# The last 256 columns of the residual seeded into the PSUM bank where the held products add to it

## The chip, the cores and the metric

One Trainium2 chip, all 8 of its cores, one launch of one program. The metric is the device time of the slowest core in microseconds (us), the median of the runs shown. Five cores work on real tokens (four on 128 prompt tokens each, one on the 64 tokens of the sample); the other three run the same program on zeros, so all eight take nearly the same time.

## What is computed

One step of a two-layer encoder in fp32. Each layer is a token mixer (a Mamba-2 state-space mixer in layer 0, a spatial gating MLP in layer 1) and then a squared-ReLU MLP of 4096 hidden units, and each of these four sub-layers ends in the same way, with a residual and a LayerNorm over the 1024 columns:

```python
x = layer_norm(DN_ALPHA * x + mix, ln1_g[i], ln1_b[i])
x = layer_norm(DN_ALPHA * x + sq_relu_ffn(x, ffn_w1[i], ffn_w2[i]), ln2_g[i], ln2_b[i])
...
def layer_norm(x, g, b):
    mu = jnp.mean(xf, axis=-1, keepdims=True)
    var = jnp.mean(jnp.square(xf - mu), axis=-1, keepdims=True)
    return ((xf - mu) * lax.rsqrt(var + LN_EPS) * g + b).astype(x.dtype)
```

So there are four LayerNorms; the code numbers them n = 0 to 3. What is changed lies around them.

## The kernel before

**Units and products.** The weights come as 240 units of 128x1024 values (512 KB each), through a ring of 27 places that SyncE's queue fills. ScalarE rounds each unit to its high part (`weight_hi`, L939), VectorE subtracts that from the unit for the low part (`weight_lo`, L1160; three units go to GpSimd, `POOL_RESTS`: the second unit behind each of n = 0, 1 and 2). TensorE multiplies three times per unit and half of 512 columns, high by high, low by high and high by low ("hh lh hl", L587). Each engine works through an order written out by hand: `weights.upto(u)` at a place of ScalarE's or VectorE's program means "split everything up to unit u here". Only six high parts fit, so ScalarE's unit u waits until unit u-6 is done (`unit_done`).

**The end of a sub-layer.** `last_units` (L618) holds the last four units of the sub-layer back (`held`): TensorE first gives the left 512 columns of all four their products (into `bank`, counted by `half_done`), then columns 512 to 767 (into `bank + 1`, columns 0 to 255, the second `half_done`), then columns 768 to 1023 (L629, 12 products of 256 columns each for either). The last ones go to a bank of their own, `apart_bank(n)` (bank 6 for n = 0, else 1), with start=True, so that the bank holds the held units' share alone; the share of the earlier units lies in `bank + 1`, columns 256 to 511.

**LayerNorm on VectorE** (`layer_norm`, L1367). It first splits two more units than the sub-layer has (`weights.upto(last + 2)`), then computes `residual(0)` (L1379: r = alpha x + PSUM, 512 columns), two `bn_stats` of 256 columns (L1384), `residual(1)` (512 columns, of which the last 256 lack the held units' share), a third `bn_stats`. Behind the last product stand the addition of the separate bank (L1393), the fourth `bn_stats` of r and `bn_aggr` (L1397). ScalarE takes the root (`deviation`, L1077), VectorE the reciprocal (L1416), and then r is centred and multiplied by the gain (`centre`, L1410), and scaled and shifted (`finish`, L1424) chunk by chunk; gain and shift are read from PSUM.

**What TensorE does meanwhile.** `norm_rows` (L799) spreads two gain rows (banks 2, 3) and two shift rows (banks 4, 5 for n = 0, else 6, 7) over the partitions, each a product of 512 columns (L797), counted by `norm_gain` and `norm_shift`; VectorE's first `finish` waits for `norm_shift`. Behind them come further rows that nobody reads, which only keep TensorE busy: `WARM_NORM` = 7 of them for n = 0 and 2, two fewer for n = 1, none for n = 3. For n = 1, `spread_bias(0)` follows with two rows into banks 0 and 1, behind a wait for the last addition. Then `turn_normed` (L816) transposes the first finished chunk of 128 columns, ScalarE rounds it (`round_normed`, L1085), and the first unit of the next sub-layer begins (`normed_units`, L595: units 0 and 1 with parts hh and hl, then units 2 and 3 with hh, and so on). ScalarE's order here is unit last+3, the root, unit last+4, the chunks. Nothing follows n = 3 but the output.

Of the kernel before, what the change touches and what calls it, by code (L numbers as in the profile page):

```python
# [7 lines left out]
ALU = mybir.AluOpType  # L8
ACT = mybir.ActivationFunctionType
# [5 lines left out]
D = 1024  # L15
KT = D // P
# [7 lines left out]
GROUPS, HPG, HD, NST = 8, 4, 64, 128  # L24
HEADS = GROUPS * HPG
DI = HEADS * HD
GW = HPG * HD
# [5 lines left out]
ALPHA = (2 * 2) ** 0.25  # L33
EPS = 1e-5
BANK = 512
# [3 lines left out]
UNIT = 1024  # L39
# [8 lines left out]
UNITS = U_FFN1 + 64  # L48
# [5 lines left out]
SLOTS = 6  # L54
LEAD = 4
MID = 4
WARM_START, WARM_NORM = 14, 7


def held(n):  # L60

    return 4
# [17 lines left out]
def rest_split(S, u):  # L80

    if u in POOL_RESTS:
        return S["w_lo_pool"], POOL_RESTS.index(u) + 1
    return S["w_lo"], u + 1 - sum(v < u for v in POOL_RESTS)


class Semaphores:
# [5 lines left out]
        dec_exp cb_done cbm_ready m_ready state_done hst_decayed hst_ready hf_decayed hf_ready hf_out0 hf_out1  # L93
        y_done y_off y_diag y_ready tail_out xtok_in
        gated squared rms_shifted rms_inverted normed y_turned yt_hi yt_lo
        res_ready stats stats_aggr ln_shifted ln_rstd ln_scaled xn_ready x_turned_ln xt_hi xt_lo
        hid_relu hid_turned hid_hi hid_sq hid_lo
        v_gelu v_stat v_aggr v_shifted v_rstd v_scaled v_ready v_out
        spatial_done u_gelu uv_ready uv_turned uv_hi uv_lo
# [170 lines left out]
def bank_cols(h):  # L270
    return slice(BANK * h, BANK * (h + 1))
# [8 lines left out]
    return next(c for c, (a, b) in enumerate(CHUNKS) if a <= k < b)  # L280


def apart_bank(n):

    return 1 if n else 6


def turn_bank(n, c):

    return ((4, 5, 2, 6, 3) if n else (6, 7, 2, 4, 3))[c]  # L290
# [203 lines left out]
def tensor_program(pe, m, A):  # L494
    S = m.sem
    mm = pe.matmul
# [76 lines left out]
    def tokens_unit(u, k, kn, hi, lo, bank, halves=(0, 1), add=False, hi_ready=None, lo_ready=None, parts="hh lh hl"):  # L573

        last = None
        for part in parts.split():
            x, w = lo if part == "lh" else hi, m.low(u) if part == "hl" else m.high(u)
            if part == "hh":
                pe.wait_ge(S["w_hi"], u + 1)
                if hi_ready:  # L580
                    pe.wait_ge(*hi_ready)
            elif part == "hl":
                pe.wait_ge(*rest_split(S, u))
            elif lo_ready:
                pe.wait_ge(*lo_ready)
            for h in halves:
                last = mm(m.ps[:, bank + h, :], x, w[:, bank_cols(h)], start=k == 0 and part == "hh" and not add,  # L587
                          stop=k == kn - 1 and part == "hl")
        return last

    def unit_done(last):

        last.then_inc(S["unit_done"], 1)
# [23 lines left out]

    def last_units(n, u0, kn, tile, bank):  # L618

        def columns(k, part, at, out, first):  # L620

            i, u = tile(k), u0 + k
            if part == "hh":
                pe.wait_ge(S["w_hi"], u + 1)
            elif part == "hl":
                pe.wait_ge(*rest_split(S, u))
            x = m.kl[:, i] if part == "lh" else m.kh[:, i]
            w = m.low(u) if part == "hl" else m.high(u)
            return mm(out, x, w[:, at], start=first and k == kn - held(n) and part == "hh",  # L629
                      stop=k == kn - 1 and part == "hl")  # L630

        held_units = range(kn - held(n), kn)
        for k in held_units:
            i = tile(k)
            last = tokens_unit(u0 + k, k, kn, m.kh[:, i], m.kl[:, i], bank, (0,))
        last.then_inc(S["half_done"], 1)
        for k in held_units:
            for part in "hh lh hl".split():
                last = columns(k, part, slice(BANK, BANK + GW), m.ps[:, bank + 1, 0:GW], False)
        last.then_inc(S["half_done"], 1)  # L640
        if n == 0:
            pe.wait_ge(S["hf_ready"], GROUPS)
        for k in held_units:
            for part in "hh lh hl".split():
                last = columns(k, part, slice(BANK + GW, UNIT), m.ps[:, apart_bank(n), 0:GW], True)
            unit_done(last)

    def keep_warm(bank, n):
# [130 lines left out]
    for h in range(2):  # L779
        pe.wait_ge(S["out_evac"], GO * GROUPS - 1 + h)  # L780
        last = tokens_unit(U_OUT, 0, 16, m.kh[:, 0], m.kl[:, 0], 0, (h,))
# [9 lines left out]
    out_units(range(7, 16 - held(0)))  # L791
    pe.wait_ge(S["yt_lo"], 16)
    last_units(0, U_OUT, 16, lambda k: k, 0)

    def row(bank, r, alone=True):

        return mm(m.ps[:, bank, :], m.sel[0:ROWS_K, r:r + 1].to_broadcast([ROWS_K, P]), m.rows[0:ROWS_K, :], start=True, stop=alone)  # L797

    def norm_rows(n, warm):  # L799

        first = R_NORM + 4 * n
        for h in range(2):
            last = row(2 + h, first + h)
        last.then_inc(S["norm_gain"], 1)
        for h in range(2):
            last = row((6 if n else 4) + h, first + 2 + h)
        last.then_inc(S["norm_shift"], 1)
        for _ in range(warm):
            row(0 if n else 7, first)

    def turn_normed(n, c):

        pe.wait_ge(S["xn_ready"], len(CHUNKS) * n + c + 1)
        a, b = CHUNKS[c]
        for k in range(a, b):
            last = pe.transpose(m.ps[:, turn_bank(n, c), (k - a) * P:(k - a + 1) * P], m.xn[:, k * P:(k + 1) * P], m.ident[:, :])  # L816
        last.then_inc(S["x_turned_ln"], 1)
# [41 lines left out]
    def spread_bias(h, first):  # L859

        for b in range(2):
            row(2 * h + b, first + b, alone=False)

    norm_rows(1, WARM_NORM - 2)
    pe.wait_ge(S["res_ready"], 3 * 2)
    spread_bias(0, R_BIAS + 4)
    for h in range(2):
        if h == 1:
# [63 lines left out]
def scalar_program(act, m, A):  # L932
    S = m.sem
    f = act.activation
# [7 lines left out]
    weights = Splitter(weight_hi)  # L942
# [90 lines left out]
    for g in range(1, GROUPS):  # L1033
        n = 4 * g
# [35 lines left out]
    def load_root():  # L1070

        f(m.spare[:, :], m.eps[:, :], ACT.Sqrt)

    def deviation(n):

        act.wait_ge(S["stats_aggr"], n + 1)
        f(m.dev[:, :], m.mv2[:, 1:2], ACT.Sqrt, bias=m.eps[:, :]).then_inc(S["ln_shifted"], 1)  # L1077

    def round_normed(n, last):
        weights.upto(last + LEAD - 1)  # L1080
        deviation(n)
        weights.upto(last + LEAD)
        for c, (a, b) in enumerate(CHUNKS):
            act.wait_ge(S["x_turned_ln"], len(CHUNKS) * n + c + 1)
            f(m.nh[:, a:b].rearrange("p k t -> p (k t)"), m.ps[:, turn_bank(n, c), 0:(b - a) * P], ACT.Copy  # L1085
              ).then_inc(S["xt_hi"], 1)
        weights.upto(last + LEAD + 1)
# [59 lines left out]
    ffn(1, U_FFN1)  # L1147
    weights.upto(UNITS - 1)
    deviation(3)


def vector_program(dve, m, A):
    S = m.sem
    tt, ts, stt, cp = dve.tensor_tensor, dve.tensor_scalar, dve.scalar_tensor_tensor, dve.tensor_copy
# [7 lines left out]
    weights = Splitter(weight_lo)  # L1162
# [157 lines left out]
    for g in range(1, GROUPS):  # L1320
        u, n = GU * g, 4 * g
# [44 lines left out]

    def layer_norm(n, last, bank):  # L1367

        weights.upto(min(last + 2, UNITS - 1))
        if n == 0:  # L1370
            dve.wait_ge(S["xtok_in"], 16)
            x = m.xtok
        else:
            x = m.xn
        def residual(h):

            at = bank_cols(h)
            dve.wait_ge(S["half_done"], 2 * n + h + 1)
            stt(m.r[:, at], x[:, at], ALPHA, m.ps[:, bank + h, :], ALU.mult, ALU.add).then_inc(S["res_ready"], 1)  # L1379
            dve.wait_ge(S["res_ready"], 3 * n + h + 1)  # L1380

        def statistics(q):

            dve.bn_stats(m.st[:, q], m.r[:, q * GW:(q + 1) * GW]).then_inc(S["stats"], 1)  # L1384
# [4 lines left out]
        residual(1)  # L1389
        statistics(2)  # L1390
        dve.wait_ge(S["unit_done"], last + 1)
        at = slice(D - GW, D)
        tt(m.r[:, at], m.r[:, at], m.ps[:, apart_bank(n), 0:GW], ALU.add).then_inc(S["res_ready"], 1)  # L1393
        dve.wait_ge(S["res_ready"], 3 * n + 3)
        statistics(3)
        dve.wait_ge(S["stats"], 4 * n + 4)
        dve.bn_aggr(m.mv2[:, :], m.st[:, :, :].rearrange("p a b -> p (a b)")).then_inc(S["stats_aggr"], 1)  # L1397
        dve.wait_ge(S["stats_aggr"], n + 1)
# [3 lines left out]
        def within(spread_rows, a, b):  # L1402

            h = a * P // BANK
            return spread_rows[:, h, a * P - h * BANK:b * P - h * BANK]

        def centre(a, b):

            at = slice(a * P, b * P)
            stt(m.r[:, at], m.r[:, at], m.mv2[:, 0:1], within(gain, a, b), ALU.subtract, ALU.mult  # L1410
                ).then_inc(S["ln_scaled"], 1)

# [80 lines left out]
    for q in range(4):  # L1493
        weights.upto(U_U + q + LEAD)
        at = bank_cols(q)
        stt(m.v[:, at], m.v[:, at], m.vmean[:, 0:1], m.ps[:, 4 + q, :], ALU.subtract, ALU.mult).then_inc(S["v_scaled"], 1)
    dve.wait_ge(S["v_rstd"], 1)
    for q in range(4):
        weights.upto(U_U + 4 + q + LEAD)
        at = bank_cols(q)  # L1500
# [11 lines left out]
    for h in range(2):  # L1512
        last = U_U + 8 * h + 7
# [14 lines left out]
def encoder_program(nc, A):  # L1528
    with ExitStack() as ctx:
        m = Memory(nc, ctx)  # L1530
        block = ctx.enter_context(nc.Block())

        @block.sync
        def _(eng):
            sync_program(eng, m, A)

        @block.gpsimd
        def _(eng):
            pool_program(eng, m, A)

        @block.scalar
        def _(eng):
            scalar_program(eng, m, A)

        @block.tensor
        def _(eng):
            tensor_program(eng, m, A)

        @block.vector
        def _(eng):  # L1550
            vector_program(eng, m, A)
# [116 lines left out]
```

## Time and profile before

| | |
|---|---|
| runs shown | 532.99, 534.16, 563.37 us; median 534.16 us |
| the profiled execution | 533.05 us, span 531.3 us on its slowest core (core 4), 1.75 us around it |
| spans of the eight cores | 529.7 to 531.3 us |
| TensorE / VectorE / ScalarE / GpSimd busy | 98% / 88% / 70% / 22% |
| granted TensorE clock, mean | 0.997 |

The span runs from a core's first to its last instruction. Matmuls are pipelined, so the start-to-start distance, not the length of a record, tells how fast they pass. In rows of the timeline, "x11" merges eleven records of one kind, and what stands in brackets is the idle time ahead of the group and what ended it; no brackets means that the engine did not stand idle. All views are of core 4.

### The profile page before, as it was taken

The page shows a single profiled execution, that of the slowest core. Times are in us where ns is not written, and L with a number is a line of the kernel's source. Part 1 is how long each engine was busy: PE and PEld are TensorE (multiplying, and loading weights), DVE is VectorE, ACT ScalarE, POOL GpSimd, SP SyncE. Part 2 cuts the span into 40 slices and gives each one's busy share as a digit, 9 for nine tenths or more (in the row PEclk, how much of TensorE's full clock was granted, in tenths as well). Part 3 has the DMA queues.
Part 4 walks back from the last instruction along what each step waited for, and adds up shares of the span by engine and source line. Part 5 has one row for each costly group of instructions (what it writes and reads, how often), then busy time and mean ns, then how long its engine had stood idle before and what let it go on. Part 6 is the DMA issues. An engine that isn't in the chain of part 4 may idle for free.

```text
span 531.3 us, 7517 instructions; the slowest of 8 cores (529.7 to 531.3 us)
## 1 busy us (share of the span) xinstructions
PE 518.1 (98%) x2615; PEld 435.6 (82%) x2615; DVE 465.6 (88%) x679; ACT 370.7 (70%) x501; POOL 116.9 (22%) x144
## 2 busy tenths in 40 slices
PE   8999999999999999999999999999999999999995
PEld 7788889898989898877788888888778888888884
DVE  4698969797979797999999897989999899989796
ACT  5595656565656565776599788839767839979780
POOL 1084643434343434223140000020100020000000
PEclk9999999999999999999999999999999999999998
DMA  8799934343434443499999999999999999999911
GB/s 246 201 315 334 349 138 133 126 134 124 136 122 124 136 140 119 127 299 334 342 312 333 347 331 312 348 338 309 343 334 311 332 342 336 323 336 341 318 60 39
DMA packets 38612, 133.18 MB, mean 251 GB/s; under 512 B 5248, under 2 KB 5760, under 8 KB 38512
## 3 DMA queue, kind: packets, MB, share of 16 engines
q1 hardware_dynamic: 37696, 130.04, 75.3%
q0 software_dynamic: 880, 2.67, 1.9%
q8 instruction: 21, 0.34, 0.3%
q14 instruction: 15, 0.12, 0.1%
HBM read 130.55 MB, written 2.15 MB: 250 GB/s over the span
## 4 chain that ended last, share of the span: by engine, by line
PE 79%; DVE 13%; DMA 3%; SPq 2%; issue 2%; POOL 1%; ACT 0%; DVEq 0%; ACTq 0%; POOLq 0%
PE ps L587 40%; PE ps L511 20%; DVE wlow L1160 7%; PE ps L569 3%; DMA mask<-mask 3%; PE ps L553 2%; PE ps L629 2%; PE ps L734 2%; DVE acc L1206 2%; PE ps L797 2%; PE ps L827 1%; PE ps L711 1%; PE ps L747 1%; POOL mv L428 1%; DVE wider_low L1160 1%
## 5 line engine op out<-in xcount | busy, mean ns | idle before, releaser
L1160 DVE TENSOR_TENSOR wlow<-wraw,wh 128x1024 fp32r<-128x1024 f32 x188 | 220.8, 1227 | 6.3 <-ACT wh L939 6.2
L939 ACT ACTIVATE wh<-wraw 128x1024 fp32r<-128x1024 f32 x190 | 191.6, 1064 | 16.5 <-PE ps L629 7.8
L511 PE MATMUL ps<-xs,wh 128*128 128x512 f32 x384 | 94.0, 394 | 0.0
L511 PEld LDWEIGHTS ps<-xs,wh 128*128 128x128 f32 x384 | 71.2, 188 | 15.2 <-DVE xs L1166 0.2
L1206 DVE SCALAR_TENSOR_TENSOR acc<-raw,conv_w,acc 128x512 f32<-128x512 f32 (+1 forms) x96 | 62.9, 656 | 3.0 <-ACT acc L969 0.4
L587 PE MATMUL ps<-wh,nh 128*128 128x512 f32 x192 | 60.3, 397 | 0.8 <-ACT nh L1085 0.8
L587 PE MATMUL ps<-wh,nl 128*128 128x512 f32 x192 | 59.0, 391 | 0.0
L1160 DVE TENSOR_TENSOR wider_low<-wider,wh 128x1024 fp32r<-128x1024 f32 x48 | 56.4, 1222 | 2.3 <-ACT wh L939 2.1
L587 PE MATMUL ps<-wh,kh 128*128 128x512 f32 x176 | 56.4, 393 | 0.0
L587 PE MATMUL ps<-wh,kl 128*128 128x512 f32 x176 | 55.7, 389 | 0.0
L939 ACT ACTIVATE wh<-wider 128x1024 fp32r<-128x1024 f32 x49 | 49.4, 1066 | 8.4 <-PE ps L587 5.0
L511 PE MATMUL ps<-xs,wlow 128*128 128x512 f32 x192 | 48.6, 389 | 0.0
L587 PE MATMUL ps<-wlow,kh 128*128 128x512 f32 x139 | 44.5, 393 | 2.0 <-DVE wlow L1160 2.0
L511 PEld LDWEIGHTS ps<-xs,wlow 128*128 128x128 f32 x192 | 36.0, 188 | 7.5
L587 PE MATMUL ps<-wlow,nh 128*128 128x512 f32 x136 | 42.1, 391 | 0.0
L587 PEld LDWEIGHTS ps<-wh,nl 128*128 128x128 f32 x192 | 35.8, 188 | 7.6
L587 PEld LDWEIGHTS ps<-wh,nh 128*128 128x128 f32 x192 | 34.9, 188 | 7.6 <-issue 1.2
L428 POOL TENSOR_SCALAR mv<-upto,da_h 128x128 fp32r<-128x128 f32 x32 | 27.5, 875 | 51.3 <-PE ps L722 36.6
L587 PEld LDWEIGHTS ps<-wh,kl 128*128 128x128 f32 x176 | 33.0, 188 | 7.0
L986 ACT ACTIVATE act<-acc 128x512 f32<-128x512 f32 x24 | 15.2, 631 | 32.9 <-DVE acc L1206 32.9
L587 PEld LDWEIGHTS ps<-wh,kh 128*128 128x128 f32 x176 | 32.6, 188 | 6.3
L587 PEld LDWEIGHTS ps<-wlow,kh 128*128 128x128 f32 x139 | 26.0, 188 | 9.5 <-DVE wlow L1160 4.2
(188 smaller groups left out, 759.0 us busy)
## 6 DMA issues: line engine op xcount, KB each, us to landing
wraw<-wstream SPq DMA_DIRECT2D x191, 512.0 KB, 17.9
wider<-wstream SPq DMA_DIRECT2D x49, 512.0 KB, 18.2
xr<-x SPq DMA_DIRECT2D x8, 256.0 KB, 6.7
h<-ssm_in POOLq DMA_DIRECT2D x8, 128.0 KB, 5.5
out_ssm_out<-hf POOLq DMA_DIRECT2D x8, 128.0 KB, 4.7
xtok<-x_tok SPq DMA_DIRECT2D x1, 512.0 KB, 7.6
wst<-w_spatial SPq DMA_DIRECT2D x1, 512.0 KB, 10.8
out_v_rows<-v POOLq DMA_DIRECT2D x1, 512.0 KB, 8.0
```

The source lines that it names most:

```text
L428: last = pool.tensor_scalar(m.mv[:, part, e], m.upto[:, :], da[:, h:h + 1], None, ALU.mult)
L511: return mm(m.ps[:, b, :], w[:, k * P:(k + 1) * P], x[:, k, :], start=first, stop=last)
L553: last = mm(m.ps[:, b, 0:2 * CT].rearrange("p (a t) -> p a t", a=2), w[:, at], m.xs[:, :, k, T - CT:T], start=(k, n) == (0, 0), stop=(k, n ...
L569: last = mm(m.ps[:, b, 0:GW], own(x, 4 * half + i), w[:, i * GW:(i + 1) * GW], start=(half, n, i) == (0, 0, 0), stop=(half, n, i) == (1, 2 ...
L587: last = mm(m.ps[:, bank + h, :], x, w[:, bank_cols(h)], start=k == 0 and part == "hh" and not add, stop=k == kn - 1 and part == "hl")
L629: return mm(out, x, w[:, at], start=first and k == kn - held(n) and part == "hh", stop=k == kn - 1 and part == "hl")
L734: mm(m.ps[:, 6, 0:GW], m.btok[:, c], m.xw[:, c], start=c == 0, stop=c == NCH - 2)
L797: return mm(m.ps[:, bank, :], m.sel[0:ROWS_K, r:r + 1].to_broadcast([ROWS_K, P]), m.rows[0:ROWS_K, :], start=True, stop=alone)
L939: f(m.high(u), m.landed(u), ACT.Copy).then_inc(S["w_hi"], 1)
L986: f(out, m.acc[:, u % 2, t0:T], ACT.Silu).then_inc(S["silu_done"], 1)
L1160: tt(m.low(u), m.landed(u), m.high(u), ALU.subtract).then_inc(S["w_lo"], 1)
L1206: stt(a, r[:, t0 + k:T + k], w[:, k:k + 1], a, ALU.mult, ALU.add).then_inc(S["conv_tap"], 1)
```

## The change

VectorE writes alpha x + (the earlier units' share) of the last 256 columns into the separate region of PSUM ahead of the held units' last products, as soon as the last unit that is not held is done; those products then add to it (start=False). TensorE waits for it (`seeded`) behind the left half of the held units. The addition L1393 is gone, `residual(1)` covers 256 columns, and the fourth `bn_stats` reads PSUM. ScalarE copies the region into r behind the root (`copy_apart`), VectorE's last `centre` waits for that copy, and so do TensorE's instructions that write the same bank: the second shift row of n = 2, the bias rows of n = 1, the first transpose of n = 0. On VectorE the units last+1 and last+2 stand behind the seed; on ScalarE unit last+4 stands behind the second chunk. `WARM_NORM` is 4 in place of 7. TensorE's wait for `hf_ready` at n = 0 is gone.

```diff
-WARM_START, WARM_NORM = 14, 7
+WARM_START, WARM_NORM = 14, 4
-def apart_bank(n):
-    return 1 if n else 6
+def apart(m, n):
+    bank, first = ((6, GW), (1, 0), (7, GW), (1, 0))[n]
+    return m.ps[:, bank, first:first + GW]
...
 def last_units(n, u0, kn, tile, bank):
-            return mm(out, x, w[:, at], start=first and k == kn - held(n) and part == "hh",
-                      stop=k == kn - 1 and part == "hl")
+            return mm(out, x, w[:, at], start=False, stop=k == kn - 1 and part == "hl", skip_group_check=True)
...
         last.then_inc(S["half_done"], 1)
+
+        pe.wait_ge(S["seeded"], n + 1)
         for k in held_units:
...
-        if n == 0:
-            pe.wait_ge(S["hf_ready"], GROUPS)
         for k in held_units:
             for part in "hh lh hl".split():
-                last = columns(k, part, slice(BANK + GW, UNIT), m.ps[:, apart_bank(n), 0:GW], True)
+                last = columns(k, part, slice(BANK + GW, UNIT), apart(m, n))
...
 def norm_rows(n, warm):
         for h in range(2):
+            if (n, h) == (2, 1):
+                pe.wait_ge(S["stats"], 4 * (n + 1))
+                pe.wait_ge(S["apart_copied"], n + 1)
             last = row((6 if n else 4) + h, first + 2 + h)
...
 def turn_normed(n, c):
+        if (n, c) == (0, 0):
+            pe.wait_ge(S["apart_copied"], 1)
...
     norm_rows(1, WARM_NORM - 2)
-    pe.wait_ge(S["res_ready"], 3 * 2)
+    pe.wait_ge(S["stats"], 4 * 2)
+    pe.wait_ge(S["apart_copied"], 2)
     spread_bias(0, R_BIAS + 4)
...
+    def copy_apart(n):
+        act.wait_ge(S["stats"], 4 * n + 4)
+        f(m.r[:, D - GW:D], apart(m, n), ACT.Copy).then_inc(S["apart_copied"], 1)
...
 def round_normed(n, last):
         weights.upto(last + LEAD - 1)
         deviation(n)
-        weights.upto(last + LEAD)
+        copy_apart(n)
         for c, (a, b) in enumerate(CHUNKS):
+            if c == 2:
+                weights.upto(last + LEAD)
...
 def layer_norm(n, last, bank):
-        weights.upto(min(last + 2, UNITS - 1))
+        weights.upto(last)
...
+        dve.wait_ge(S["unit_done"], last + 1 - held(n))
+        stt(apart(m, n), x[:, D - GW:D], ALPHA, m.ps[:, bank + 1, GW:2 * GW], ALU.mult, ALU.add).then_inc(S["seeded"], 1)
+        weights.upto(min(last + 2, UNITS - 1))
+
         def residual(h):
-            stt(m.r[:, at], x[:, at], ALPHA, m.ps[:, bank + h, :], ALU.mult, ALU.add).then_inc(S["res_ready"], 1)
+            stt(m.r[:, at], x[:, at], ALPHA, m.ps[:, bank + h, 0:width], ALU.mult, ALU.add).then_inc(S["res_ready"], 1)
...
-        at = slice(D - GW, D)
-        tt(m.r[:, at], m.r[:, at], m.ps[:, apart_bank(n), 0:GW], ALU.add).then_inc(S["res_ready"], 1)
-        dve.wait_ge(S["res_ready"], 3 * n + 3)
-        statistics(3)
+        dve.bn_stats(m.st[:, 3], apart(m, n)).then_inc(S["stats"], 1)
...
         def centre(a, b):
+            if b == KT:
+                dve.wait_ge(S["apart_copied"], n + 1)
```

(`width` is 512 for h = 0 and 256 for h = 1. `copy_apart(3)` stands behind `deviation(3)` at the end of ScalarE's program.)

## Rows read from the trace of the kernel before

**Rows 1.** Chain that ended last, in order of time (start us, us, what), of the whole span
```profile
251.49 2.87 PE ps L629 x24
...
349.50 2.56 PE ps L797 x11
...
429.43 2.56 PE ps L797 x11
...
524.61 0.43 DVE r L1393
```

**Rows 2.** Timeline, TensorE, third LayerNorm (n = 2); start us, us, engine, line, operation
```profile
429.27 2.72 PE L797 MATMUL ps<-rows,sel 96*128 96x512 f32 x11
431.83 0.48 PE L816 MATMUL ps<-ident,xn 128*128 128x128 f32 x2
432.56 0.70 PE L587 MATMUL ps<-wh,nh 128*128 128x512 f32 x2 [0.26 <-ACT nh L1085]
```

**Rows 3.** Timeline, VectorE, third LayerNorm
```profile
425.45 1.22 DVE L1160 TENSOR_TENSOR wider_low<-wider,wh 128x1024 fp32r<-128x1024 f32 x1
...
429.47 0.42 DVE L1393 TENSOR_TENSOR r<-r,ps 128x256 f32<-128x256 f32 x1 [0.29 <-PE ps L629]
429.93 0.43 DVE L1384 BATCH_NORM_STATS2 st<-r 128x6 f32<-128x256 f32 x1
...
431.31 0.61 DVE L1424 SCALAR_TENSOR_TENSOR xn<-r,rstd,ps 128x128 f32<-128x128 f32 x2
```

**Rows 4.** Timeline, ScalarE, third LayerNorm
```profile
430.69 0.29 ACT L1077 ACTIVATE dev<-mv,singles 128x1 f32<-128x1 f32 x1 [1.17 <-DVE mv L1397]
430.89 1.04 ACT L939 ACTIVATE wh<-wider 128x1024 fp32r<-128x1024 f32 x1
432.14 0.48 ACT L1085 ACTIVATE nh<-ps 128x128 fp32r<-128x128 f32 x2 [0.20 <-PE ps L816]
433.97 0.39 ACT L1085 ACTIVATE nh<-ps 128x256 fp32r<-128x256 f32 x1 [1.35 <-PE ps L816]
```

**Rows 5.** Timeline, VectorE, first LayerNorm (n = 0)
```profile
244.04 8.03 DVE L1160 TENSOR_TENSOR wlow<-wraw,wh 128x1024 fp32r<-128x1024 f32 x7
251.99 0.68 DVE L1379 SCALAR_TENSOR_TENSOR r<-xtok,ps 128x512 f32<-128x512 f32 x1
252.70 0.75 DVE L1384 BATCH_NORM_STATS2 st<-r 128x6 f32<-128x256 f32 x2
253.37 0.67 DVE L1379 SCALAR_TENSOR_TENSOR r<-xtok,ps 128x512 f32<-128x512 f32 x1
...
254.86 0.43 DVE L1384 BATCH_NORM_STATS2 st<-r 128x6 f32<-128x256 f32 x1
```

**Rows 6.** Timeline, TensorE, first LayerNorm
```profile
250.99 0.50 PE L587 MATMUL ps<-wlow,kh 128*128 128x512 f32 x1 [0.17 <-DVE wlow L1160]
251.32 0.28 PE L629 MATMUL ps<-wh,kh 128*128 128x256 f32 x1
```

**Rows 7.** Timeline, VectorE, fourth LayerNorm (n = 3)
```profile
521.74 0.69 DVE L1379 SCALAR_TENSOR_TENSOR r<-xn,ps 128x512 f32<-128x512 f32 x1 [1.55 <-PE ps L587]
```

**Rows 8.** Groups by line and shape (count, busy us, mean ns, idle before)
```profile
L1424 DVE SCALAR_TENSOR_TENSOR xn<-r,rstd,ps 128x256 f32<-128x256 f32 x11 | 5.2, 478 | 0.2
...
L992 ACT ACTIVATE btok<-ps 128x512 f32<-128x512 f32 x8 | 4.8, 596 | 0.0
...
L1486 DVE BATCH_NORM_STATS2 st<-v 128x6 f32<-128x512 f32 x4 | 2.6, 690 | 0.0
...
L1424 DVE SCALAR_TENSOR_TENSOR xn<-r,rstd,ps 128x128 f32<-128x128 f32 x6 | 1.8, 345 | 0.2
...
L1176 DVE TENSOR_TENSOR wdts<-wdt,wdts 128x256 fp32r<-128x256 f32 x1 | 0.4, 419 | 0.0
```

**Rows 9.** Timeline, TensorE, the start of the first sub-layer's closing product
```profile
226.32 0.50 PE L587 MATMUL ps<-wlow,kh 128*128 128x512 f32 x1 [1.46 <-DVE wlow L1160]
```

**Rows 10.** Windows: busy us (and count) by engine, PEclk, DMA share, GB/s
```profile
225.00:230.00 5.00, 3.16 (x14) 2.40 (x15) 5.00 (x8) 4.81 (x8) 0.00 (x0) 1.00 1.02 320
```

More of the change, by code:

```diff
@@ L95 @@
         gated squared rms_shifted rms_inverted normed y_turned yt_hi yt_lo
-        res_ready stats stats_aggr ln_shifted ln_rstd ln_scaled xn_ready x_turned_ln xt_hi xt_lo
+        seeded apart_copied res_ready stats stats_aggr ln_shifted ln_rstd ln_scaled xn_ready x_turned_ln xt_hi xt_lo
         hid_relu hid_turned hid_hi hid_sq hid_lo
@@ L586, in tokens_unit @@
             for h in halves:
+                read = k == kn - 1 or (kn > KT and h == 1 and k == kn - 1 - held(0))
                 last = mm(m.ps[:, bank + h, :], x, w[:, bank_cols(h)], start=k == 0 and part == "hh" and not add,
-                          stop=k == kn - 1 and part == "hl")
+                          stop=read and part == "hl")
         return last
@@ L618, in last_units, with columns @@
     def last_units(n, u0, kn, tile, bank):
-        def columns(k, part, at, out, first):
+        def columns(k, part, at, out):
             i, u = tile(k), u0 + k
@@ L628, in columns @@
             w = m.low(u) if part == "hl" else m.high(u)
-            return mm(out, x, w[:, at], start=first and k == kn - held(n) and part == "hh",
-                      stop=k == kn - 1 and part == "hl")
+            return mm(out, x, w[:, at], start=False, stop=k == kn - 1 and part == "hl", skip_group_check=True)
         held_units = range(kn - held(n), kn)
@@ L636, in last_units @@
         last.then_inc(S["half_done"], 1)
+        pe.wait_ge(S["seeded"], n + 1)
         for k in held_units:
             for part in "hh lh hl".split():
-                last = columns(k, part, slice(BANK, BANK + GW), m.ps[:, bank + 1, 0:GW], False)
+                last = columns(k, part, slice(BANK, BANK + GW), m.ps[:, bank + 1, 0:GW])
         last.then_inc(S["half_done"], 1)
-        if n == 0:
-            pe.wait_ge(S["hf_ready"], GROUPS)
         for k in held_units:
             for part in "hh lh hl".split():
-                last = columns(k, part, slice(BANK + GW, UNIT), m.ps[:, apart_bank(n), 0:GW], True)
+                last = columns(k, part, slice(BANK + GW, UNIT), apart(m, n))
             unit_done(last)
@@ L1149, in scalar_program @@
     deviation(3)
+    copy_apart(3)
 def vector_program(dve, m, A):
@@ L1374, in layer_norm @@
             x = m.xn
+        dve.wait_ge(S["unit_done"], last + 1 - held(n))
+        stt(apart(m, n), x[:, D - GW:D], ALPHA, m.ps[:, bank + 1, GW:2 * GW], ALU.mult, ALU.add).then_inc(S["seeded"], 1)
+        weights.upto(min(last + 2, UNITS - 1))
         def residual(h):
-            at = bank_cols(h)
+            width = GW if h else BANK
+            at = slice(BANK * h, BANK * h + width)
             dve.wait_ge(S["half_done"], 2 * n + h + 1)
-            stt(m.r[:, at], x[:, at], ALPHA, m.ps[:, bank + h, :], ALU.mult, ALU.add).then_inc(S["res_ready"], 1)
-            dve.wait_ge(S["res_ready"], 3 * n + h + 1)
+            stt(m.r[:, at], x[:, at], ALPHA, m.ps[:, bank + h, 0:width], ALU.mult, ALU.add).then_inc(S["res_ready"], 1)
+            dve.wait_ge(S["res_ready"], 2 * n + h + 1)
         def statistics(q):
```

## The prediction

> **What bounds the kernel now.** I read the page's busy shares first (TensorE 98%, so only its pauses and its idle rows can give time), then the chain that ended last, then the timeline of TensorE, VectorE and ScalarE around each LayerNorm. In the chain [rows 1] the reader is to see that at n = 0, 1 and 2 it runs through TensorE: the held products and then eleven rows of L797, of which only four (with n = 1's bias rows, six) are needed. At n = 3 it runs through VectorE, from the addition L1393 on.
>
> In the timelines the reader is to see why. At n = 2 the row train lasts from 429.27 to the transposes at 431.83, 11 x 0.233 us [rows 2]. VectorE's path reaches the same moment: last product over at 429.43 [rows 1], addition at 429.47, fourth statistics at 429.93, first `finish` at 431.31 [rows 3], 0.345 long [rows 8], so over at 431.655, and the transposes 0.175 later. So a shorter VectorE path pays only because the train is cut too: three rows fewer are 0.70 us, and the path gets 0.46 shorter.
>
> **The step that is removed.** Addition to statistics is 0.46 us, start to start [rows 3]. It stands behind the last product at all four LayerNorms: gross 4 x 0.46 = 1.84 us. What is late next differs.
>
> **n = 3.** VectorE stands idle for 1.55 us ahead of its first residual [rows 7], which covers the seed, and neither TensorE's rows nor ScalarE's copy bind: no idle rows follow, the root stands ahead of the copy, and only the last `centre`, behind one `finish`, needs the copy. Whole gain: -0.46.
>
> **n = 0.** Here VectorE is the late one. Its unit splits run seven in a row, 1.136 apart, from 244.04 to 251.99 [rows 5], and TensorE waits for the sixth (the last unit of the sub-layer, 249.72 + 1.22 = 250.94, product at 250.99) [rows 6]. The seed goes behind the sixth: at 250.86. I take 0.48 for it, the `finish` of the same operation and width [rows 8]; the form that writes PSUM has no row, so the ends are 0.345 (128 columns) [rows 8] and 0.69 (512) [rows 7]. It ends at 251.34, so TensorE's 256-column products begin at 251.39 in place of 251.32, and a product behind a wait holds the next one for 0.33 in place of 0.23 [rows 2, 6]: 0.17 late, over at 251.49 + 2.87 + 0.17 = 254.53 [rows 1].
> On VectorE the next operation begins 0.09 before a record's end (units 1.22 long, 1.136 apart): seventh unit at 251.25, `residual(0)` at 252.39, two statistics at 252.39 + 0.71 = 253.10, `residual(1)` 0.67 later at 253.77 [rows 5], now 256 columns, 0.48 + 0.03, third statistics at 254.28, and 0.34 later the fourth, at 254.62 (the last product is in time, 254.53 + 0.04). Before it began at 254.86 [rows 5]. Gain 0.24. The train, now 8 x 0.233, ends ahead of that. An error in the seed's length counts here once: -0.14 to +0.21.
>
> **n = 2, the seed.** The last split that is moved behind it began at 425.45 [rows 3]; so the seed stands there, 425.45 to 425.93, and TensorE needs it at 429.43 - 2.87 = 426.56: covered by 0.6. Behind it queue the unit (425.84), `residual(0)` (426.98), and by n = 0's steps the third statistics end their turn at 429.20, against the last product at 429.47: covered by 0.27. n = 1 has the same order of operations.
>
> **n = 2, the shift row.** This is where the change costs. The second shift row writes the bank that holds the seeded sum, so TensorE waits behind three rows (429.27 + 0.70 = 429.97) for ScalarE's copy. With the path 0.46 shorter the root starts at 430.23; the next instruction of ScalarE started 0.20 after the root [rows 4], so the copy starts at 430.43. For 128x256 out of PSUM I take 0.39 [rows 4]; the ends are 0.28 (128 columns, 0.48 for two that start 0.20 apart [rows 4]) and 0.60 (512) [rows 8]. Over at 430.82; from such a copy to the next product 0.14 (432.14 + 0.28 = 432.42 to 432.56) [rows 2, 4]: the row starts at 430.96. Then 0.33 and four idle rows x 0.233: transposes at 432.22. VectorE, which needs the row (0.50 as a record behind a wait, 0.04 to hand over), starts `finish` at 431.50 and would allow them at 432.02. So TensorE decides: 432.22 against 431.83, a loss of 0.39. The idle rows stand behind the wait, where they delay instead of filling.
>
> **n = 1.** The train is as long as at n = 2 [rows 1], so I read it on n = 2's times: six rows to 430.67, the wait to 430.96, then two bias rows 0.33 + 0.23, transposes at 431.52. VectorE allows 431.37. Gain 0.31 in place of 0.46.
>
> **Edits that I cost at nothing.** ScalarE's unit last+4 moves behind two chunks: it began at 430.89 ahead of them and now begins near 432, takes 1.04 and must be over by the third chunk, before which ScalarE stood idle for 1.35 (433.97) [rows 4]; without that cover, at most the 1.04 at n = 0 to 2. No DMA is issued or moved; SyncE only waits for units done, which shift with TensorE. The wait for `hf_ready` that goes had long been met: VectorE did that work ahead of its seven splits.
>
> **The fourth statistics out of PSUM.** The trace has none such; the ends are 0.43 from SBUF [rows 3] and 0.69 for 512 columns [rows 8], a cost of 0 to 0.26 at each n, 0 to 1.04 in all. I take 0: an operation with two inputs and 256 columns takes 0.42 with one from PSUM [rows 3] and 0.419 with both from SBUF [rows 8].
> The Trainium skill (VectorE: DVE Perf Modes, § The TRN2 errata) speaks against this: its table has a fixed part of 120 cycles at 0.96 GHz from PSUM and 58 from SBUF. An estimate from that page is 0.065 us for each of the four, and the sum below would be -0.36 in place of -0.62. The trace does not agree for two-input operations, as the pair of rows just named shows; for statistics no run here shows it yet.
>
> **Sum.** -0.24 - 0.31 + 0.39 - 0.46 = -0.62 us. The profiled execution took 533.05 us (span 531.3), so 532.43, told as 532.4. That execution lies 1.1 below the median of the runs shown, 534.16, and beside the fastest, 532.99. A measurement of this kernel tells about 2%, 10.7 us, from no change; this is 0.1%.
>
> **Rivals.**
> *The whole gain.* Neither copy nor shift row binds, all four pay 0.46: -1.84, 531.2 us. For it: n = 3 pays in full. Against it: the root, copy and row at n = 2 are a chain whose links all have rows; it would need the row hidden and the idle rows too.
> *Slower: the copy on TensorE's path.* At n = 1 and n = 2 TensorE now waits for ScalarE. Each t by which copy and hand-over last longer than I take counts twice, so the change is slower from t = 0.31 on. With a copy of 0.60 that starts only when the root's record is over, t = 0.21 + 0.09 = 0.30; with a hand-over as slow as 0.26 (0.12 more, TensorE's idle time there [rows 2]) t = 0.42, and the sum +0.22: 533.3 us. Against it: the copies of that width take 0.39.
> *Statistics dear in PSUM.* Slower from 0.155 each on; at the far end +1.04 - 0.62 = +0.42: 533.5 us.
> *The clock falls.* At n = 2 TensorE pauses for 1.0 us with fewer idle rows behind it. At the lower of its two levels, 1.2 in place of 2.4 GHz, each us of its work costs another: 5 us if it took as long as the window of [rows 10], 537.4 us. Against it: in a window with 3.16 of 5 us busy and a pause of 1.46 the granted clock stayed at 1.00 [rows 9, 10].
> *The products overwrite the seed.* Same instructions and waits, hence the same time.
>
> **How the numbers follow.** Forecast 0.60, whole gain 0.12, late copy 0.13, dear statistics 0.10, clock 0.02, something that no row shows 0.03. The likeliest case's own range takes the ends of the seed (-0.14, +0.21) and of the copy, twice (-0.22, +0.42): 532.1 to 533.1. The bounds together: low -1.84; high, seed +0.21, copy +0.42, statistics +1.04 on -0.62, +1.05: 531.2 to 534.1. Executions of one kernel differ here by 1.2 (532.99 to 534.16), so I widen by a little on either side: 530.8 to 534.6. None of the cases reaches 10.7 us: within 2% 0.97, faster 0.01, slower 0.02 (the clock case drawn out over many us).
>
> **What would show it.** After the change: statistics within 0.05 of the last product at n = 1, 2 and 3, and VectorE, not TensorE, late at n = 0; the four last product to root distances shorter by 0.46 (by about 0.4 at n = 0, whose products end later); a pause of TensorE near 1.0 us within n = 2's rows and 0.3 ahead of n = 1's bias rows; from the last product to the transposes 0.39 more at n = 2, 0.31 less at n = 1; from the last product to the end 0.46 less at n = 3. Wrong: a statistics record well over 0.43, a copy over 0.6, a granted clock under 1.00 ahead of n = 3, or a chain that enters ScalarE's unit last+4.

## The result, and the profile after

The changed kernel takes 541.28 us, the kernel before 533.73 (medians): 1.0145 times as long, interval 1.0125 to 1.0164. In some executions of any of these kernels the cores of one die or of both show a lower mean granted clock and the time is longer (563.37 us of the kernel before is one); medians, here and below, are over all executions, ratios and their intervals only over the others. The change made the kernel some 7.6 us slower, where 0.6 us less was forecast; the time lies outside the range.

The profiled execution took 541.35 us, span 539.6 on core 7. The page, its head and the granted clock in 40 slices:

```profile
span 539.6 us, 7509 instructions; the slowest of 8 cores (536.2 to 539.6 us)
...
PEclk9999999999999999999899999999999979999999
```

Two slices inside the span now have a clock below full speed, at the first and the third LayerNorm. The chain, which ran through TensorE at n = 0 to 2 [rows 1], has three new entries:

```profile
251.47 3.00 DVE wlow L1176
...
265.27 14.36 PE ps L589 x62
...
348.68 3.17 DVE wider_low L1176
...
429.91 3.00 DVE wider_low L1176
...
445.91 14.32 PE ps L589 x62
...
530.44 2.88 PE ps L631 x24
533.35 0.44 DVE st L1414
```

Each is one single unit split of VectorE, the one behind the seed, with 3.0 us or more in place of 1.22. The landmarks between them tell where the time went. The kernel before has, in the same view (the x24 are the held units' 256-column products, the x62 the first long run of the next sub-layer):

```profile
262.09 14.32 PE ps L587 x62
...
346.63 2.87 PE ps L629 x24
...
426.56 2.87 PE ps L629 x24
...
437.15 14.32 PE ps L587 x62
...
521.70 2.88 PE ps L629 x24
```

From the first x62 to the second it is 180.64 us in place of 175.06 (+5.58: n = 1 and n = 2), from the second to the last x24 84.53 in place of 84.55 (nothing), from there to the end of the span 9.16 in place of 9.60 (-0.44: n = 3, as forecast). The rest of the +8.3 of the span, 3.2, lies at and ahead of n = 0 (0.19 ahead: the sub-layer's last unit, at 250.99 before [rows 6], comes at 251.18).

VectorE at n = 2, to be read against [rows 3]:

```profile
429.49 0.42 DVE L1393 SCALAR_TENSOR_TENSOR ps<-xn,ps 128x256 f32<-128x256 f32 x1
429.82 3.10 DVE L1176 TENSOR_TENSOR wider_low<-wider,wh 128x1024 fp32r<-128x1024 f32 x1
432.84 0.67 DVE L1401 SCALAR_TENSOR_TENSOR r<-xn,ps 128x512 f32<-128x512 f32 x1
...
435.00 0.41 DVE L1414 BATCH_NORM_STATS2 st<-ps 128x6 f32<-128x256 f32 x1
```

The seed takes 0.42 and is in time; the unit behind it takes 3.10, so that the fourth statistics start at 435.00, 1.53 behind the last product, which is over at 433.47 (the 24 products run from 430.44 on and take 3.03, as before). GpSimd at the same moment, in the kernel after and in the kernel before:

```profile
429.18 2.65 POOL L474 TENSOR_TENSOR wider_low<-wider,wh 128x1024 fp32r<-128x1024 f32 x1 [30.12 <-ACT wh L947]
```

```profile
425.14 3.80 POOL L473 TENSOR_TENSOR wider_low<-wider,wh 128x1024 fp32r<-128x1024 f32 x1 [30.14 <-ACT wh L939]
```

This is the unit last+2, GpSimd's. Before, its record ends at 428.94, 2.27 behind VectorE's last unit (425.45 + 1.22 = 426.67 [rows 3]): it began inside VectorE's row of units and got its turn at their end. After, it ends at 431.83, 2.26 behind the unit that precedes the seed (its row of units began at 423.81 and took 5.76, so it ends at 429.57, 0.08 into the seed's record), and VectorE's unit ends at 432.92, 1.09 behind that. So the two units never work at once: before, GpSimd waited for VectorE; after, VectorE waits for GpSimd, and the place where they changed turns is the seed.

TensorE behind the held products of n = 0, n = 1 and n = 2 (the last to be read against [rows 2]):

```profile
258.32 0.58 PE L823 MATMUL ps<-ident,xn 128*128 128x128 f32 x2 [1.81 <-DVE xn L1445]
...
355.40 0.70 PE L798 MATMUL ps<-rows,sel 96*128 96x512 f32 x2 [1.28 <-ACT r L1085]
...
433.31 0.86 PE L798 MATMUL ps<-rows,sel 96*128 96x512 f32 x3
436.45 2.37 PE L798 MATMUL ps<-rows,sel 96*128 96x512 f32 x5 [2.28 <-ACT r L1085]
438.62 0.63 PE L823 MATMUL ps<-ident,xn 128*128 128x128 f32 x2
```

It stands for 1.81 us at n = 0, 1.28 at n = 1 and 2.28 at n = 2, and there its five rows then take 2.17 to the transposes in place of five at 0.233. The windows (PEclk is the first number behind the count of POOL) show why:

```profile
258.00:261.00 3.00, 2.47 (x7) 1.71 (x8) 2.93 (x8) 1.47 (x3) 0.00 (x0) 0.68 1.03 350
261.00:264.00 3.00, 3.00 (x14) 2.50 (x13) 3.00 (x5) 0.77 (x2) 0.00 (x0) 0.75 1.02 325
...
353.00:356.00 3.00, 1.72 (x8) 1.03 (x7) 2.83 (x10) 0.57 (x2) 0.00 (x0) 1.00 1.01 358
...
437.00:440.00 3.00, 2.75 (x8) 1.88 (x7) 2.71 (x7) 0.93 (x3) 0.00 (x0) 0.50 0.98 358
440.00:443.00 3.00, 3.00 (x9) 2.29 (x8) 2.35 (x5) 0.90 (x2) 0.00 (x0) 0.50 1.04 360
```

Behind n = 2 the granted clock is at its lower level, 1.2 GHz; behind n = 0 for part of the time; at n = 1, where TensorE stood for 1.28, it stayed full. At n = 2 the way from the transposes to the x62 took 7.29 us in place of 5.32: 1.97 us for the clock, beside the slow rows ahead of it. (e1 below has the same work there at the full clock, in 5.34.)

So the +8.3 can be split at the transposes, which start at 258.32, 355.94 and 438.62 in place of 256.75, 351.89 and 431.83. They come later by 1.4 us at n = 0, 0.9 at n = 1 and 1.8 at n = 2, some 4.1 together. Slower TensorE work at the lower clock adds 1.6 behind n = 0 (6.95 from the transposes to the x62 in place of 5.34), and 0.9 in the five rows of n = 2 (2.17 in place of e1's 1.23) and 2.0 behind them: some 4.5. So some half of the loss is the clock, as a consequence of the late unit.

### The profile page after: what moved, and what is told of

It is laid out like the page before. It is cut to its first block, busy times and chain, and to the rows that moved or that the text cites. A ratio compares the mean times of both kernels' runs of the same rounds, so it can differ in the third digit from the quotient of the medians.

```text
span 539.6 us, 7509 instructions; the slowest of 8 cores (536.2 to 539.6 us)
## 1 busy us (share of the span) xinstructions
PE 520.9 (97%) x2606; PEld 435.7 (81%) x2606; DVE 469.8 (87%) x679; ACT 372.2 (69%) x505; POOL 116.2 (22%) x144
## 4 chain that ended last, share of the span: by engine, by line
PE 75%; DVE 18%; DMA 2%; issue 2%; ACT 2%; POOL 1%; SPq 0%; DVEq 0%; ACTq 0%; POOLq 0%
PE ps L589 35%; PE ps L512 22%; DVE wlow L1176 8%; PE ps L570 4%; DVE wider_low L1176 3%; PE ps L554 3%; DMA xr<-x 2%; PE ps L735 2%; PE ps L834 1%; DVE acc L1222 1%; PE ps L712 1%; PE ps L748 1%; POOL mv L429 1%; PE ps L894 1%; PE ps L798 1%
## 5 line engine op out<-in xcount | busy, mean ns | idle before, releaser
L589 PE MATMUL ps<-wh,nh 128*128 128x512 f32 x192 | 62.3, 409 | 0.8 <-ACT nh L1100 0.8
L1176 DVE TENSOR_TENSOR wider_low<-wider,wh 128x1024 fp32r<-128x1024 f32 x48 | 60.4, 1301 | 2.3 <-ACT wh L947 2.1
```

The costliest lines, as they stand in the source:

```text
L1176: tt(m.low(u), m.landed(u), m.high(u), ALU.subtract).then_inc(S["w_lo"], 1)
```

## The experiments

**e1, GpSimd behind VectorE.** The changed kernel, one line more in GpSimd's split:

```diff
     def weight_lo(u):
         pool.wait_ge(S["w_hi"], u + 1)
+        pool.wait_ge(*rest_split(S, u - 1))
         pool.tensor_tensor(m.low(u), ...
```

> The changed kernel with one wait more: GpSimd begins its unit (last+2) only when VectorE's unit last+1 is over. Theory P (the cost is that GpSimd gets in ahead of VectorE's unit behind the seed, and VectorE's unit then waits for GpSimd's whole operation): that unit is back at 1.22 us at n = 0, 1 and 2, GpSimd's takes some 2.3, no clock falls, and the time is that of the forecast, 532 to 533 us, 0.3 to 1 under the kernel before. Rival S (the seed itself, its write into PSUM, the accumulation on it or the hand-overs cost the time): it stays near 541.

Measured: 532.66 us, ratio to the kernel before 0.998 (0.9969 to 0.9991). VectorE and GpSimd at n = 2:

```profile
425.73 0.42 DVE L1394 SCALAR_TENSOR_TENSOR ps<-xn,ps 128x256 f32<-128x256 f32 x1
426.06 1.22 DVE L1177 TENSOR_TENSOR wider_low<-wider,wh 128x1024 fp32r<-128x1024 f32 x1
427.19 0.68 DVE L1402 SCALAR_TENSOR_TENSOR r<-xn,ps 128x512 f32<-128x512 f32 x1
...
429.75 0.43 DVE L1415 BATCH_NORM_STATS2 st<-ps 128x6 f32<-128x256 f32 x1 [0.30 <-PE ps L632]
```

```profile
427.43 2.40 POOL L475 TENSOR_TENSOR wider_low<-wider,wh 128x1024 fp32r<-128x1024 f32 x1 [32.11 <-DVE wider_low L1177]
```

The unit is at 1.22 again, with seed, PSUM write and all hand-overs in place: the whole slowdown is gone, and rival S with it. The granted clock is 1.00 behind n = 0 and n = 2. GpSimd's 2.40 lie beside VectorE's residuals and statistics and lengthen none of them.

**e2, a gap in the kernel before.** No seed and no new wait of TensorE, only an operation at that place:

```diff
-        weights.upto(min(last + 2, UNITS - 1))
+        weights.upto(last)
...
+        dve.bn_stats(m.st[:, 3], x[:, D - GW:D]).then_inc(S["seeded"], 1)
+        weights.upto(min(last + 2, UNITS - 1))
+        dve.wait_ge(S["seeded"], n + 1)
```

> The kernel before with one operation more: a bn_stats of 256 columns from SBUF on VectorE, 0.43 us, at the seed's place between the units last and last+1; its result is overwritten, nothing waits for it, and no seed, PSUM write or new wait of TensorE is there. P: GpSimd gets in at that place, the unit behind takes 3.0 to 3.3 us in place of 1.22, VectorE's residuals come 1.6 to 2.3 us later at n = 0, 1 and 2, and the time rises by 5 to 6 us, to 539, more where the clock falls (up to 543). S: only VectorE's 0.33 us at n = 0 shows, under 534.5.

Measured: 543.67 us, ratio 1.0183 (1.015 to 1.0216), at the upper end of what was expected or just over it. An operation of 0.42 us whose result nobody reads costs 8 to 11.5 us:

```profile
430.34 0.42 DVE L1375 BATCH_NORM_STATS2 st<-xn 128x6 f32<-128x256 f32 x1
430.67 3.09 DVE L1160 TENSOR_TENSOR wider_low<-wider,wh 128x1024 fp32r<-128x1024 f32 x1
```

```profile
430.03 2.65 POOL L473 TENSOR_TENSOR wider_low<-wider,wh 128x1024 fp32r<-128x1024 f32 x1 [30.08 <-ACT wh L939]
```

**e7, the same gap closed.** As e2, but the operation reads SBUF twice:

```diff
-        dve.bn_stats(m.st[:, 3], x[:, D - GW:D]).then_inc(S["seeded"], 1)
+        tt(m.r[:, D - GW:D], x[:, D - GW:D], x[:, D - GW:D], ALU.add).then_inc(S["seeded"], 1)
```

> e2 with another operation at the same place: an addition of 256 columns that reads SBUF twice, 0.42 us, in place of the bn_stats that reads it once. Its result is overwritten. Theory P, sharpened: GpSimd gets in only where VectorE runs an operation that does not read two inputs from SBUF; an operation that does keeps it out, so VectorE's units stay at 1.22 us and the time is at most 0.8 us over before, under 534.6. Rival (any further operation, or the delay of unit last+1 by 0.33 us, lets GpSimd in): as e2, 540 or more.

Measured: 534.39 us, ratio 1.0007 (0.9987 to 1.0026). Same place, same length, and GpSimd stays out:

```profile
427.82 0.42 DVE L1375 TENSOR_TENSOR r<-xn 128x256 f32<-128x256 f32 x1
428.15 1.22 DVE L1160 TENSOR_TENSOR wider_low<-wider,wh 128x1024 fp32r<-128x1024 f32 x1
```

```profile
427.51 4.14 POOL L473 TENSOR_TENSOR wider_low<-wider,wh 128x1024 fp32r<-128x1024 f32 x1 [30.08 <-ACT wh L939]
```

GpSimd's record begins ahead of the operation, as in e2, but it now holds the wait: 431.65 is 2.28 behind the end of VectorE's unit. So it is not a further operation as such, or the delay, that lets GpSimd in. The two that let it in, the bn_stats of e2 and the seed (a scalar_tensor_tensor with its other input from PSUM), read SBUF once; those that kept it out, of either length, read it twice.

**e6, the wait alone in the kernel before.** e1's line in the kernel before.

> The kernel before with only GpSimd's new wait. Theory P: in the kernel before GpSimd's unit was already blocked until VectorE's row of units was over (its record of 3.4 to 5.2 us holds the wait), so its end moves by less than 0.5 us, its record shrinks to some 2.4 us, and the time stays within 0.3% of before. Rival (the new wait itself makes kernels faster, and e1's gain is that): 1 us or more under before.

Measured: 533.92 us, ratio 1.0005 (0.9984 to 1.0025). GpSimd's record shrinks, and its end moves by 0.28 only: it ends at 430.67, 2.55 behind VectorE's unit (over at 428.12), in place of 2.27.

```profile
428.27 2.40 POOL L474 TENSOR_TENSOR wider_low<-wider,wh 128x1024 fp32r<-128x1024 f32 x1 [31.81 <-DVE wider_low L1161]
```

So the long records of the kernel before were waits. The wait alone shows no gain, so e1's isn't put down to it (the two intervals overlap a little).

**e4, no unit for GpSimd.** In the changed kernel `POOL_RESTS = ()` and GpSimd's three `weight_lo` calls taken out; VectorE splits these units too.

> The changed kernel with GpSimd's three units given to VectorE (1.14 us more on VectorE at n = 0, 1 and 2 ahead of residual(0)). P: no unit takes longer than 1.25 us, VectorE is 0.9 to 1.1 us late at n = 0 to 2 in place of 1.7 to 1.9, and the time is 534.5 to 536 us, under the changed kernel by 5 or more. S: VectorE has only more to do, so over 541.

Measured: 536.09 us, at the upper end of what was expected, ratio 1.0039 (1.0022 to 1.0055). More work for VectorE makes the changed kernel 5 us faster, as no unit waits any more (two take 2.36 together). It is still slower than before: VectorE is late (TensorE waits 1.09 us for it at n = 0, 1.54 for the copy at n = 2), and behind both the clock fell here too (on the slowest core to 0.66 and 0.77, and to 0.74 and 0.69, in windows of 3 us).

**e3, the contention with TensorE kept at work.** More idle rows, at n = 2 ahead of the wait:

```diff
             if (n, h) == (2, 1):
+                for _ in range(9):
+                    row(0, first)
...
-        for _ in range(warm):
+        for _ in range({0: 12, 1: 7, 2: 0, 3: 0}[n]):
```

> The changed kernel with its contention left in and TensorE kept at work: 12 idle rows at n = 0 in place of 4, 7 at n = 1 in place of 2, and at n = 2 nine idle rows ahead of the wait for the copy and none behind it. P with the clock as a second part: VectorE's unit still takes 3.1 us, the granted clock stays at 1.00 behind n = 0 and n = 2, and the time falls to about 537 us (+1.3 at n = 0, +0.8 at n = 1, +1.7 at n = 2, -0.45 at n = 3 over the kernel before). If the clock is no part of it (idle time alone): 540 to 541.

Measured: 537.37 us, ratio 1.007 (1.0049 to 1.0091); the units still take up to 3.3 us. The time came as expected, the clock only in part. On the slowest core (4, span 537.0) and on core 5 (span 532.9), behind n = 2:

```profile
435.00:438.00 3.00, 2.10 (x7) 1.27 (x7) 2.24 (x7) 1.52 (x4) 0.00 (x0) 0.90 0.96 330
438.00:441.00 3.00, 3.00 (x11) 2.20 (x10) 2.96 (x7) 0.52 (x2) 0.00 (x0) 0.53 1.00 351
```

```profile
435.00:438.00 3.00, 3.00 (x17) 2.41 (x16) 2.96 (x6) 1.48 (x3) 0.00 (x0) 1.00 1.00 340
438.00:441.00 3.00, 3.00 (x16) 2.44 (x15) 2.48 (x6) 1.71 (x3) 0.00 (x0) 1.00 1.01 335
```

The rows kept the clock up behind n = 0 on both, and behind n = 2 on core 5 and the six others but not on core 4, though all ran the same program and TensorE paused for 0.20 and 0.51 us there on each. So some 4 of the 7.6 us come with TensorE's pauses, the clock and the four idle rows behind n = 2's wait together; how much is the clock alone, this run doesn't separate.

**e8, the old number of idle rows.** e1 with `WARM_NORM` 7.

> e1 with WARM_NORM 7, as before the change. By the prediction's reading the row train would now end later than VectorE's path: transposes later by 0.6 at n = 0, 0.3 at n = 1 and 0.7 at n = 2 than in e1, and the time 1.6 us over e1, about 534.2, no faster than the kernel before. Rival (the three rows are free): 532.7 as e1.

Measured: 534.55 us, ratio 1.001 (0.9992 to 1.0029), against e1's 0.998. From x24 to x24 its trace is 0.51, 0.31 and 0.66 us longer than e1's at n = 0, 1 and 2. The path that is shorter by 0.46 gives nothing when the train is not cut: this step of the prediction holds.

**e5 and e9, the seed of n = 2 in bank 1.** e1 with

```diff
-    bank, first = ((6, GW), (1, 0), (7, GW), (1, 0))[n]
+    bank, first = ((6, GW), (1, 0), (1, 0), (1, 0))[n]
...
-            if (n, h) == (2, 1):
-                pe.wait_ge(S["stats"], 4 * (n + 1))
-                pe.wait_ge(S["apart_copied"], n + 1)
...
-        if (n, c) == (0, 0):
-            pe.wait_ge(S["apart_copied"], 1)
+        if n != 1 and c == 0:
+            pe.wait_ge(S["apart_copied"], n + 1)
```

> e1 (GpSimd behind VectorE's unit last+1) with the seed of n = 2 in bank 1 in place of 7, so that no shift row waits for ScalarE's copy; the first transpose waits for it. Theory: in e1, n = 2 lost 0.34 from the last product to the transposes because the shift row and four idle rows stood behind the copy; here it gains 0.46 as the path is shorter, so 0.8 us under e1, 531.8 us, and 1.5 to 1.9 under the kernel before. Rival: the row's wait was cover for something else and e1's time stays, 532.7.

Measured: 532.13 us, ratio 0.9965 (0.9949 to 0.9981). e5 computes something else: what comes out fits products that replace the seed at n = 2. e9 has one product more in the loop over the sub-layer's units, and in it they add again:

```diff
+        if k == 9:
+            mm(m.ps[:, 1, 0:GW], m.sel[0:ROWS_K, 0:1].to_broadcast([ROWS_K, P]), m.rows[0:ROWS_K, 0:GW], start=True, stop=True)
```

> e5 with one product more, a row of 256 columns (start=True, nobody reads it) that TensorE writes into the seed's region of bank 1 at n = 2 ahead of the seed, behind unit 8 of the sub-layer. In e5 the products of n = 2 overwrote the seed in place of adding to it; the theory is that the transposes, each with start=True, had left most of that bank marked as not written, and that this row marks the region as written, so that the products add. Time: e5 and 0.12 to 0.23 for the row, 532.0 to 532.4, 1.2 to 1.8 under the kernel before. If the row binds or the copy does after all: 532.7 as e1.

Measured: 532.71 us, ratio 0.9973 (0.996 to 0.9987), by the interval faster than the kernel before by 0.7 to 2.1 us. TensorE at n = 2 in e1, where the shift row waits, and in e9:

```profile
429.55 0.86 PE L799 MATMUL ps<-rows,sel 96*128 96x512 f32 x3
431.22 1.40 PE L799 MATMUL ps<-rows,sel 96*128 96x512 f32 x5 [0.81 <-ACT r L1086]
432.45 0.38 PE L824 MATMUL ps<-ident,xn 128*128 128x128 f32 x2
```

```profile
429.48 2.02 PE L799 MATMUL ps<-rows,sel 96*128 96x512 f32 x8
431.47 0.59 PE L820 MATMUL ps<-ident,xn 128*128 128x128 f32 x2
```

From the row train's start to the transposes 2.90 us become 1.99: the place has the 0.8 that was expected, and from n = 2's x24 to n = 3's it is 94.62 in place of e1's 95.51. But the median is not under e1's, as 532.0 to 532.4 would have been, and the intervals of e1 and e9 overlap, so that the runs don't tell their times apart.

## Why the prediction was wrong

**The step that failed** is "n = 2, the seed" ("Behind it queue the unit (425.84), `residual(0)` (426.98)", "covered by 0.27"), and the same sum at n = 0 and n = 1. It moved a unit behind the seed and kept its length, 1.22 with the next operation 1.136 after its start. The unit took 3.08, 3.27 and 3.10 at n = 0, 1 and 2. The step asked what is queued behind the seed on VectorE and who waits for it, but not who else wants what VectorE lets go of there. GpSimd's unit stands in no term of the prediction, though its records spoke: 5.22 us at n = 0, 3.36 at n = 1 and 3.80 at n = 2 for units of one size, each ending some 2.3 behind VectorE's row.

e1, e2 and e7 show the mechanism: VectorE's unit and GpSimd's, each with two inputs from SBUF, exclude one another for the whole operation. In a row of such units GpSimd waits until the row is over; one operation of 0.42 us that reads SBUF once, and GpSimd is in for some 2.3 us. The Trainium skill (SBUF — State Buffer, § Who interferes with whom) states the rule behind this: VectorE and GpSimd share a pair of ports as an exclusive lock, an operation of VectorE with two SBUF inputs contends with a GpSimd operation that reads SBUF, one with at most one, outside the 2-port modes, doesn't, and "Issue order, not op shape, decides who blocks." These runs agree in the first three clauses: 3.09 in e2, 1.22 in e7. Of the last they show a limit: in e7 GpSimd's record begins at 427.51, ahead of VectorE's operations at 427.82 and 428.15, and both still went first. Read against the seed (one input from SBUF, one from PSUM), that rule speaks against the step; with the lengths of these rows the unit behind the seed is some 1.9 us longer (3.10 - 1.22) at each of n = 0, 1 and 2.

**The rivals.** The late copy (0.36 in e1), the dear statistics (0.41 to 0.43) and the whole gain were none of it. The clock, to which I gave 0.02, did fall, as a consequence: TensorE's pause at n = 2 was 2.28 in place of the 1.0 of the forecast, at n = 0 1.81 in place of next to none. The ground for the 0.02 was weak besides: one window on one core, whose pause of 1.46 left the clock at 1.00 [rows 9, 10], while on the slowest core of e4 it fell behind one of 1.09.

**The other steps**, with the contention out (e1). Its chain has the x24 at these places:

```profile
252.56 2.98 PE ps L632 x24
...
347.29 2.87 PE ps L632 x24
...
426.84 2.88 PE ps L632 x24
...
522.35 2.88 PE ps L632 x24
```

| | forecast | e1, distance between the x24 against before |
|---|---|---|
| n = 0 | -0.24 | 94.73 against 95.14: -0.41 |
| n = 1 | -0.31 | 79.55 against 79.93: -0.38 |
| n = 2 | +0.39 | 95.51 against 95.14: +0.37 |
| n = 3 | -0.46 | 531.5 - 522.35 = 9.15 against 9.60: -0.45 |
| sum | -0.62 | -0.87; by the runs' ratio -1.1 (-0.5 to -1.7) |

(251.49 is n = 0's x24 before [rows 1]. e1's span is 531.5 all the same, as its profiled execution is 1.07 later already at the last unit of n = 0's sub-layer: 252.06 against 250.99 [rows 6], as far apart as at VectorE's work 29 us ahead of it.) So the working held for what it contained, within 0.2. At n = 0 it was 0.17 short: the seed took 0.42, not 0.48, `residual(1)` 0.40, and the transposes followed the first `finish` by 0.40 in place of 0.51, since before the train of eleven rows held them back there too (254.20 + 11 x 0.233 is their 256.75, within 0.02). ScalarE's copy started 0.20 behind the root, as taken. The statistics out of PSUM took 0.43, as from SBUF: 0 was the right end. The 0.065 us more that the Trainium skill (VectorE: DVE Perf Modes, § The TRN2 errata) would give do not show.

## What to carry to other kernels

Ask of an operation that is put between two others of VectorE not only how long it takes, but whether it lets GpSimd in: a GpSimd operation with its inputs in SBUF then holds up VectorE's next operation with two SBUF inputs for its whole length (2.26 us here). A GpSimd record that is far longer than another of the same size may hold a wait, and its end, less the end of VectorE's row, is then its true length. Where GpSimd's result isn't urgent, one wait puts it behind the critical operation: here it turned +7.6 us into -1.

## What the runs showed of the hardware that was not expected

- The granted clock is a matter of the single core, and the length of TensorE's pause alone doesn't decide it. In e3, behind the same pauses of 0.20 and 0.51 us at n = 2, it was 0.53 on core 4 and 1.00 on the seven others. In the changed kernel, behind a pause of 1.8 us at n = 0, it fell on seven cores and stayed at 1.00 on core 2; behind 2.28 us at n = 2 it fell on all eight, behind 1.28 at n = 1 on none. In e4, behind 1.1 us at n = 0, it fell on three cores and stayed on five. What tells the cores apart, these runs don't show.
- Whether products add to what VectorE wrote depends on what TensorE last did in that region of the bank. In e5 the last writers were four transposes of 128 columns, taken to count as products with start=True, and by its result the products replaced the seed; one row over the region ahead of it (e9) made them add. The Trainium skill (PSUM — Partial Sum Buffer, § The four PSUM rules) says that marks which only TensorE changes decide whether a product adds or overwrites, that VectorE's writes leave them alone, and that a product with start=True clears them over the whole bank and sets them where it writes. The pair e5 and e9 agrees: by that rule the last of the four transposes left marks on its own 128 columns alone, and the row of e9 leaves them on all 256.
